# The second half of an MLP by Strassen's products: the sums of inputs and weights move from GpSimd to VectorE, and the split of a pair's weight sums becomes one operation

**Trace summary.** How to read it: one execution, slowest core, us unless ns; L and a number is a source line. 1 busy time by engine, 2 the same in 40 slices (tenths; PEclk the granted TensorE clock), 3 DMA queues, 4 the chain that set the end, 5 groups by cost and what they waited for, 6 DMA issues and landing times.

```text
span 2692.9 us, 44807 instructions
## 1 busy us (share of the span) xinstructions
PE 2550.8 (95%) x16421; PEld 2448.6 (91%) x16421; DVE 1691.1 (63%) x2915; ACT 1092.2 (41%) x2140; POOL 369.6 (14%) x347
## 2 busy tenths in 40 slices
PE   8998997999999999999999899988999999999998
PEld 7998987999999998999999677767999999999998
DVE  5323664576555699988423576764576555599987
ACT  4102334444343354544223455554444443354543
POOL 0000000000000265630000000000000000265620
PEclk9998997999999999999999999999999999999999
DMA  3325542123333423221243212120123333423221
GB/s 124 98 89 138 145 129 78 42 70 104 100 99 101 160 80 112 80 88 47 83 144 94 60 53 74 53 89 25 34 78 104 100 98 102 160 80 112 79 87 65
DMA packets 290074, 246.29 MB, mean 91 GB/s; under 512 B 18504, under 2 KB 270880, under 8 KB 289936
## 3 DMA queue, kind: packets, MB, share of 16 engines
q1 hardware_dynamic: 236504, 191.10, 23.2%
q10 hardware_dynamic: 53432, 53.38, 6.1%
HBM read 175.65 MB, written 68.72 MB: 91 GB/s over the span
## 4 chain that ended last, share of the span: by engine, by line
PE 65%; issue 18%; DVE 10%; ACT 4%; POOL 2%; DMA 1%; SPq 1%; ACTq 0%; DVEq 0%; POOLq 0%
PE PS L572 19%; PE PS L574 18%; PE PS L573 18%; PE PS L1125 3%; PE PS L1158 2%; DVE Y L2446 2%; DVE WL L1896 2%; PE PS L1144 2%; ACT P L1824 1%; DVE DVL L2435 1%; DVE X L1930 1%; DVE Y L1928 1%; PE PS L1077 1%; PE PS L1134 1%; DVE HL L2427 1%
## 5 line engine op out<-in xcount | busy, mean ns | idle before, releaser
L572 PE MATMUL PS<-XH,WH 128*128 128x352 f32 x2736 | 902.5, 330 | 39.3 <-ACT RB L1662 17.6
L574 PE MATMUL PS<-XH,WL 128*128 128x352 f32 x2736 | 883.9, 323 | 0.0
L573 PE MATMUL PS<-XL,WH 128*128 128x352 f32 x2736 | 882.7, 323 | 0.0
L572 PEld LDWEIGHTS PS<-XH,WH 128*128 128x128 f32 x2736 | 518.1, 189 | 50.2 <-ACT RB L1662 22.0
L573 PEld LDWEIGHTS PS<-XL,WH 128*128 128x128 f32 x2736 | 518.9, 190 | 0.0
L574 PEld LDWEIGHTS PS<-XH,WL 128*128 128x128 f32 x2736 | 517.8, 189 | 0.0
L1896 DVE TENSOR_TENSOR WL<-WR,WH 128x1024 fp32r<-128x1024 f32 x180 | 227.3, 1264 | 220.1 <-ACT WH L1270 217.3
L1270 ACT ACTIVATE WH<-WR 128x1024 fp32r<-128x1024 f32 x180 | 190.5, 1058 | 376.7 <-PE PS L574 163.5
L572 PE MATMUL PS<-HH,WH 128*128 128x352 f32 x584 | 189.8, 325 | 1.2 <-DVE HL L2374 0.8
L574 PE MATMUL PS<-HH,WL 128*128 128x352 f32 x584 | 188.7, 323 | 0.0
L573 PE MATMUL PS<-HL,WH 128*128 128x352 f32 x584 | 188.4, 323 | 0.0
(11 more groups left out here) (324 smaller groups left out, 4567.7 us busy)
## 6 DMA issues: line engine op xcount, KB each, us to landing
h_s<-HO SPq DMA_DIRECT2D x192, 176.0 KB, 1.9
WR<-in_w_up SPq DMA_DIRECT2D x64, 512.0 KB, 4.5
WR<-in_w_down SPq DMA_DIRECT2D x64, 512.0 KB, 3.5
STG<-h_s SPq DMA_DIRECT2D x32, 528.0 KB, 5.2
proj_s<-STG ACTq DMA_DIRECT2D x24, 528.0 KB, 2.7
WR<-in_w_in_a SPq DMA_DIRECT2D x24, 512.0 KB, 3.9
SQ<-h_s SPq DMA_DIRECT2D x16, 528.0 KB, 7.0
WR<-in_w_kv SPq DMA_DIRECT2D x16, 512.0 KB, 3.9
```

The costliest lines, as they stand in the source:

```text
L572: pe.matmul(out, lh, rh, start=start, stop=False, skip_group_check=skip)
L573: pe.matmul(out, lh, rl, start=False, stop=False, skip_group_check=skip)
L574: return pe.matmul(out, ll, rh, start=False, stop=stop, skip_group_check=skip)
```

**Timings so far.**

| what | value |
|---|---|
| time, median of 3 | 2693.57 us (2691.88 to 2698.66) |
| profiled execution, its own time | 2694.93 us |
| its span | 2692.9 us |
| busy: TensorE / VectorE / ScalarE / GpSimd | 95% / 63% / 41% / 14% of the span |
| granted TensorE clock, mean over the span | 0.981 of full speed |
| TensorE waiting for ScalarE's copies into RB, 920 to 1190 us | 11.4 us |
| VectorE waiting for GpSimd's sums before DVL, 920 to 1190 us | 15.3 us |
| ScalarE copy of 128x1024, mean | 1.058 us |
| two VectorE additions of 128x352 from PSUM, back to back (at 1028.68 us) | 0.95 us |

**Task.**

```python
D_MODEL = 1024
SEQ = 1024          # and DEC_SEQ = 32 frames of a second group: 1056 columns in all
D_FF = 4 * D_MODEL

def sqrelu_mlp(x, w_up, w_down):
    return jnp.square(jax.nn.relu(x @ w_up)) @ w_down
```

**Change tried.** VectorE now issues `mixes` and `weight_sums` in its own order: the mixes in steps 1 and 2 of a group and the weight sums in each step, after the fourth of the kept products was added. GpSimd has no work left in this half. The four weight sums of a step lie next to each other in the buffers, so that ScalarE splits all four by one copy of 128x1024 and VectorE by one subtraction of 128x1024, instead of four each of 128x256. TensorE's eighth and ninth product trade places, and ScalarE's split of the weights waits for the ninth instead of the eighth.

```diff
         def dv(v, d):
-            return v if v < 3 else 3 + d % 2
+            return v + 1 if v < 3 else 4 * (d % 2)
+        def four(d):
+            return slice(d % 2, d % 2 + 4)
...
                     # TensorE, end of down_quad
+                    pe.wait_ge(st_s, c + 3)
+                    product(bank + 1, summed(3), plain(1, 2), False)
                     pe.wait_ge(st_s, c + 4)
                     product(bank, fixed(1, 1), combined(3), False)
-                    pe.wait_ge(dn_lo, v + 4)
-                    product(bank + 1, summed(3), plain(1, 2), False)
...
                 def dsum_hi(j, d):
                     dn = (d + 1) % 4
-                    for v in (1, 0, 2, 3):
-                        act.wait_ge(dn_sum, first_sum(l, j) + (sum_place(j, d) + (1, 2, 4, 3)[v]))
-                        act.activation(DVH[:, dv(v, dn), :], DVF[:, dv(v, dn), :], ACT.Copy).then_inc(dn_hi, 1)
+                    act.wait_ge(dn_sum, first_sum(l, j) + (sum_place(j, d) + 4))
+                    act.activation(DVH[:, four(dn), :], DVF[:, four(dn), :], ACT.Copy).then_inc(dn_hi, 1)
...
-                        act.wait_ge(st_mm, 9 * q + (base_e + 8))
+                        act.wait_ge(st_mm, 9 * q + (base_e + 9))
                         split_hi(d % 2, 2 * j + (ud // 2 + 1 + d // 2), None)
...
                 # VectorE
+                def mixes(j, odd, kk):
+                    a, c, n = raw_h(j, kk), raw_h(j, kk + 2), first_sum(l, j - 1) + mix_place(j - 1, kk)
...
+                    dve.tensor_tensor(t1, a[:, grp(2)], a[:, grp(1)], ALU.subtract).then_inc(dn_sum, 1)
+                    dve.wait_ge(dn_sum, n + 1)
+                    dve.tensor_tensor(t2, c[:, grp(2)], t1, ALU.subtract).then_inc(dn_sum, 1)
+                    dve.wait_ge(dn_sum, n + 2)
+                    dve.tensor_tensor(t3, a[:, grp(1)], t2, ALU.subtract).then_inc(dn_sum, 1)
+                    dve.tensor_tensor(t4, c[:, grp(1)], t2, ALU.subtract).then_inc(dn_sum, 1)
+                def weight_sums(j, d):
...
+                    dve.tensor_tensor(s1, a21, a22, ALU.add).then_inc(dn_sum, 1)
+                    dve.wait_ge(dn_sum, n + 1)
+                    dve.tensor_tensor(s2, s1, a11, ALU.subtract).then_inc(dn_sum, 1)
+                    dve.wait_ge(dn_sum, n + 2)
+                    dve.tensor_tensor(s4, a12, s2, ALU.subtract).then_inc(dn_sum, 1)
...
+                    dve.tensor_tensor(s3, a21, a11, ALU.subtract).then_inc(dn_sum, 1)
...
                 def dsum_lo(j, d):
                     dn = (d + 1) % 4
-                    dve.wait_ge(dn_sum, first_sum(l, j) + (sum_place(j, d) + 4))
-                    for i, v in enumerate((1, 0, 2, 3)):
-                        dve.wait_ge(dn_hi, 4 * (4 * j + (d - 3)) + (4 * NW * l + i + 1))
-                        dve.tensor_tensor(DVL[:, dv(v, dn), :], DVF[:, dv(v, dn), :], DVH[:, dv(v, dn), :].bitcast(F32), ALU.subtract)\
-                            .then_inc(dn_lo, 1)
+                    dve.wait_ge(dn_hi, 4 * j + (NW * l + d - 2))
+                    dve.tensor_tensor(DVL[:, four(dn), :], DVF[:, four(dn), :], DVH[:, four(dn), :].bitcast(F32), ALU.subtract)\
+                        .then_inc(dn_lo, 1)
...
                         add_kept(4, 1, 2, 0, 5)
+                        if d in (1, 2) and not last:
+                            mixes(j + 1, 1 - odd, d - 1)
+                        if not (last and d == 3):
+                            weight_sums(j, d)
+                        add_bank(7, 1, 0, 7)
                         if not (last and d == 3):
                             dsum_lo(j, d)
-                        add_bank(7, 1, 0, 7)
...
-                        add_bank(8, 1, 1, bank)
-                        add_bank(9, 0, 2, bank + 1, 3)
+                        add_bank(8, 0, 2, bank + 1, 3)
+                        add_bank(9, 1, 1, bank)
...
             # GpSimd
-            def down(l, u0, g0):
...
```

More of the change, by code:

```diff
@@ L967, in down_quad @@
                     q = 4 * j + (d - 4)
-                    e, c, v = 9 * q + (STEPS * l + 9 * NQ), 4 * q + (KEPT * l + 3 * NQ), 4 * q + 4 * NW * l
+                    e, c, v = 9 * q + (STEPS * l + 9 * NQ), 4 * q + (KEPT * l + 3 * NQ), q + (NW * l + 1)
                     hh, hl = inner(odd)
@@ L1007, in down_quad @@
                     pe.wait_ge(st_s, c + 1)
-                    pe.wait_ge(dn_lo, v + 1)
+                    pe.wait_ge(dn_lo, v)
                     if d == 0:
@@ L1012, in down_quad @@
                     product(bank + 2, fixed(0, 1), plain(1, 1), True)
-                    pe.wait_ge(dn_lo, v + 2)
                     if d == 0:
@@ L1017, in down_quad @@
                     pe.wait_ge(st_s, c + 2)
-                    pe.wait_ge(dn_lo, v + 3)
                     product(bank, summed(2), combined(2), False)
@@ L2409, in mlp @@
                 base_e, base_s = STEPS * l + 9 * NQ, KEPT * l + 3 * NQ
+                def mixes(j, odd, kk):
+                    a, c, n = raw_h(j, kk), raw_h(j, kk + 2), first_sum(l, j - 1) + mix_place(j - 1, kk)
+                    t1, t = mixed_raw(odd, kk)
+                    t2, t3, t4 = (t[:, grp(g)] for g in range(NG))
+                    for k in (kk, kk + 2):
+                        dve.wait_ge(sem(f"h_in{k}"), 16 * j + (128 * l + 16))
+                    dve.tensor_tensor(t1, a[:, grp(2)], a[:, grp(1)], ALU.subtract).then_inc(dn_sum, 1)
[5 more added lines that the diff above has]
+                def weight_sums(j, d):
+                    jn, dn, n = j + (d + 1) // 4, (d + 1) % 4, first_sum(l, j) + sum_place(j, d)
+                    dve.wait_ge(sem(f"w_in{dn % 2}"), 32 * jn + (8 * ud + 16 * (dn // 2) + 16))
+                    w = WR[:, dn % 2, :].rearrange("p (k n) -> p k n", k=4)
+                    a11, a12, a21, a22 = (w[:, 2 * k:2 * k + 2, b * P:b * P + P] for b in range(2) for k in range(2))
+                    s1, s2, s3, s4 = (DVF[:, dv(v, dn), :].rearrange("p (k n) -> p k n", k=2) for v in range(4))
+                    if not (isinstance(j, int) and j == 0):
+                        dve.wait_ge(st_mm, 9 * (4 * j + (d - 4)) + (base_e + 5))
+                    dve.tensor_tensor(s1, a21, a22, ALU.add).then_inc(dn_sum, 1)
[3 more added lines that the diff above has]
+                    dve.tensor_tensor(s4, a12, s2, ALU.subtract).then_inc(dn_sum, 1)
+                    if not (isinstance(j, int) and j == 0):
+                        dve.wait_ge(st_mm, 9 * (4 * j + (d - 4)) + (base_e + 6))
+                    dve.tensor_tensor(s3, a21, a11, ALU.subtract).then_inc(dn_sum, 1)
                 def part_lo(j, odd, d, i):
@@ L2482, in mlp @@
                         part_lo(1, 1, d, b)
+                        if b == 0 and d in (1, 2):
+                            mixes(1, 1, d - 1)
                     if d == 3:
+                        for t in range(6):
+                            dve.wait_ge(sem(f"ho{t}"), 256 * (l + 1))
+                        weight_sums(0, 3)
                         dsum_lo(0, 3)
@@ L2721, in _ @@
             boundary("b0")
             token_pow("b0", "x2")
-            down(0, U_MLP0, G_MLP0)
             boundary("b1")
@@ L2752, in _ @@
             token_pow("b2", "x2")
-            down(1, U_MLP1, G_MLP1)
             boundary("b3", False)
```

**Estimate beforehand.** The prediction took VectorE to bound the changed step at 11.7 us, over TensorE's 10.5 and the present 11.0; 0.7 us over 48 steps made about +34 us, giving 2727 us, between 2695 and 2750.

**Effect.** Change in run time: +0.54%.

The changed kernel takes 2711.19 us, the median of five runs (2706.63 to 2713.79), beside 2693.89 us for the kernel before: a ratio over the single runs of 1.0054 with a 95% interval of 1.0038 to 1.0069 (the two medians alone give 1.0064). The profiled execution took 2709.47 us with a span of 2707.7 us, 14.8 us longer than the span before. TensorE was busy 94% of it, VectorE 63%, ScalarE 40%, GpSimd 2%; the granted clock was 0.982.

A forecast was written before the change was run, and what follows sets the result against it.

The forecast's parts named there:

- difference of 0.7 us a step: In the 48 steps of both layers: new step 11.7 us against present 11.0, about +34 us in all.
- present step of 11.0 us: Kernel before: TensorE's 10.5 us for 66 matmuls plus stalls of 11.4 us over a layer's 24 steps, about 11.0 us.
- new step of 11.7: VectorE's operations 11.7 us recorded, less 1.0 overlap, plus 0.3 waits of dependent sums and 0.7 idle: 11.7 us.
- VectorE sets the step: In the changed steps VectorE's 11.7 us exceeds TensorE's 10.5; before, VectorE, 92% busy, came close to setting the step.
- The stretching by GpSimd goes: VectorE's operations on SBUF operands shorten: 744 to 526 ns for 352 columns, 685 ns to about 0.41 us for 256.
- One low part in place of four: On VectorE, four low-part subtractions of the weight sums become one of 1.23 us in each step.
- A new idle time of 0.7 us in each step for ScalarE's copy: After the sums VectorE has one 0.5 us addition, then awaits ScalarE's single copy of about 1.06 us plus signalling.
- Low parts that come late for TensorE: In steps 1 and 2 the mixes push the low parts close to when TensorE needs them; no size given.
- The prediction's other outcome: VectorE overlaps more, ScalarE's round trip hides: step 10.5 us, 23 us of stalls vanish, 2671 us; faster by over 0.3%: 0.15.

**Why the prediction had the sign right and the size wrong.**

The main cause: the two parts of the change, the moved sums and the single split, are remedies for the same cost, the stretching of VectorE's operations by GpSimd, and together they are worth less than the split alone. The low parts of the weight sums, 10.8 us in a group of four steps before, fell to 5.6 by the split alone and to 5.7 by the move alone, and only to 4.9 by both. Four kernels show it in their times:

| | weight sums split in four | split by one operation |
|---|---|---|
| sums on GpSimd | 2694 us (kernel before) | 2666.41 us |
| sums on VectorE | 2693.37 us | 2711.19 us (changed kernel) |

The last two products are exchanged in three of the four, all but the kernel before; with the exchange alone undone, the changed kernel took 2704.90 us. So with the sums on GpSimd the single split gains 28 us, and with the sums on VectorE it loses 18. Moving the sums is free with four splits and costs 45 us with one. The measured loss of 17 us is the gain of 28 less the 45.

Per group of four steps, for the fourth group of the first layer, from its first weight subtraction to the next group's:

| kernel | length, us | VectorE busy | VectorE idle |
|---|---|---|---|
| before | 45.39 | 42.39 | 3.00 |
| changed | 45.74 | 42.40 | 3.34 |
| changed, sums back on GpSimd | 43.07 | 40.04 | 3.03 |
| changed, four splits again | 44.69 | 43.11 | 1.58 |
| changed, input parts put into the gap | 44.71 | 42.31 | 2.40 |

The table shows why the gains do not add. Beside GpSimd the single split takes 2.35 us a group off VectorE's busy time, and the idle time stays (3.00 and 3.03). With the sums on VectorE nothing is stretched any more, so it takes off 0.71 (43.11 to 42.40), and VectorE is idle for 1.76 us more (1.58 to 3.34), because it made the sums itself just before and now waits for ScalarE's one copy of all four.

The step of the prediction that failed is its difference of 0.7 us a step: a present step of 11.0 us, worked out from TensorE, against a new step of 11.7, worked out from VectorE, times 48 steps, +34 us. Over the 48 steps the present one measured 11.15 us and the new one 11.35, a difference of 0.20 us, 9.5 us in all; another 5.2 us came from a place that the prediction did not price. The prediction named the stretching that goes, but never set it against the added sums.

- **VectorE sets the step: right for the changed kernel.** Edits to VectorE's work and order shortened the group (44.71 and 44.69 us of 45.74); changing only ScalarE's order (2710.16 us, 45.72 us a group) or undoing the exchange of the products (2704.90 us, 45.72) left it as it was. With the sums back on GpSimd it no longer holds: TensorE was busy for 42.70 of 43.07 us.
- **The stretching by GpSimd goes: right, and beside the single split worth less than the sums.** By the records of that group, from the kernel with the sums back on GpSimd to the changed one, the additions of ScalarE's kept copies fell from 12.7 to 8.3 us, the weights' low parts from 5.7 to 4.9, the sums' low parts from 5.6 to 4.9, and the inputs' low parts from 9.4 to 7.7: 7.6 us. The sums cost 10.9 us. With the overlap of neighbouring records taken off, VectorE was busy 2.36 us more.
- **One low part in place of four: right, and the gain hidden in the change.** Between the kernel before and the one with the single split and GpSimd's sums, the sums' low parts fell from 10.8 to 5.6 us a group; stretching moved 2.9 us of that onto the other operations, and 2.35 were left. The prediction gave this term 1.23 us a step, about right for the changed kernel, but never weighed it alone.
- **A new idle time of 0.7 us in each step for ScalarE's copy: right to the hundredth (0.70, in each step).** The copy took 1.06 us, with 0.03 us of signalling on either side, and VectorE had an addition of 0.51 to do meanwhile. Splitting in four pieces again closed this gap and brought 2693.37 us; filling it brought 2696.07. Beside the kernel before it is no loss, since it replaced a wait as long: 2.9 us a group for GpSimd before, 2.8 after. The prediction counted it in the new step and left the old wait out of the present one.
- **The present step of 11.0 us: too short.** It was worked out as TensorE's undisturbed 10.5 us plus the waits listed for TensorE, 11.4 us over 24 steps. In the fourth group it was 45.39 / 4 = 11.35: TensorE was busy for 10.75 us of it and waited 0.60. So its own time in these steps was not the undisturbed one, and the listed waits had been averaged over a last group that has no mixes.
- **The new step of 11.7 us: too long.** In the fourth group it measured 45.74 / 4 = 11.43: busy 10.60, for which the prediction had 11.7 - 1.0 = 10.7; the copy's gap 0.70; and 0.13 of other waits in place of 0.3. Besides, the prediction counted the mixes in all 48 steps, but the last group of a layer has none and took 41.06 us, 10.27 a step. In the fourth group, which has them, the forecast 0.7 us a step became 0.09.
- **Low parts that come late for TensorE: not seen.** All waits listed for TensorE in the first layer's steps of the changed kernel, 18.2 us, were for ScalarE's copies of kept products (11.4 us before).
- **Not foreseen: the time ahead of the first step.** GpSimd had made the first four sums early, beside the preceding products. VectorE makes them after its last copy of group 0, then waits for ScalarE's copy of them, which also goes ahead of ScalarE's weight split and first kept copy; TensorE stands still for 2.5 us. The interval grew by 2.6 us a layer; with these sums made earlier it fell back to 12.85 us (13.06 before) and the kernel took 2703.35 us. This is 5.2 of the 14.7 us by which the profile grew. The standstill also cost clock: in the ten layers of the profiled runs that have it (2.2 to 2.5 us), the granted clock fell to 0.50 right behind it in seven; in the six layers without it, it stayed at 1.00 there. In the changed kernel it fell in the second layer alone, whose first group took 47.95 us against 46.42 in the first.
- **The prediction's other outcome, 2671 us with TensorE at its own pace and 23 us of stalls gone:** the price was about right, the way to it was not. With the single split and the sums left on GpSimd the kernel took 2666 us, TensorE waited 2.2 us a layer for kept copies, and the 48 steps were 20.8 us shorter than before. The rest of the gain lies in stretches that no edit touches and is left open.

The Trainium skill, in "SBUF — State Buffer", section "Who interferes with whom", says that a VectorE instruction with two SBUF inputs contends with a GpSimd instruction that reads SBUF, and that one with at most one SBUF input, outside its modes that use both ports, does not. The trace agrees: 744 against 522 ns for additions from SBUF, 511 and 515 for those from PSUM.

The Trainium skill, in "GPSIMD Engine Reference", section "4.1 Engine selection", sends elementwise additions to VectorE and calls GpSimd about twice as slow with two inputs. For the operation by itself the trace agrees (0.73 us or more on GpSimd for 128x256, 0.42 on VectorE). For this kernel the measurement decides the other way: the slower engine had the time, and the move cost 45 us with the single split and gained nothing with four.

**What to carry to other kernels.**

Before work moves to the engine that sets the pace, weigh what that engine pays against what it is rid of, by its own cycle over a whole period (start of one landmark to the next), not by the listed waits of another engine. Work out the old period and the new one by the same engine. Where a change has several parts, give each its own sum and run it alone: here the split alone gained 28 us, the move alone nothing, and both together lost 17, because both shortened the same stretched operations. An operation that is split over two engines loses its merged form's gain when its inputs come last on the engine that must wait; look for other work to lie between, and for what used to run early beside the previous stage.

**What the runs showed of the hardware that was not expected.**

Relief at one operation came back as stretching at others. With GpSimd making the same sums, merging four subtractions into one took 5.2 us a group off VectorE, but the kept additions rose from 731 to 796 ns, and one input subtraction of 128x1056 took 2015 ns, 1251 with GpSimd at rest: it seems that GpSimd's sums now met other operations.

A stretched operation often took two to three times its own time while GpSimd was at work. In the kernel before, 20 of the first layer's 96 kept additions took 0.95 to 1.15 us beside 0.52; four low parts of 128x256 took 1.43 us undisturbed, and 2.9 to 4.4 us in 10 of 24 steps.

A short standstill of TensorE can halve its clock. Where it stood still for 2.2 to 2.5 us at the first step, the clock granted behind it was 0.50 for about 3 us in seven cases of ten (0.57, 0.50, 0.50 and 0.72 in the first four microseconds from 2363.18 us in the changed kernel); where it did not stand still, in none of six.

TensorE's listed waits were a poor measure of what it lost: in the fourth group of the changed kernel they come to 2.7 us, while the group took 45.74 us and the undisturbed pace of 126 matmuls in 20 us gives 41.9 for its 264, a loss of 3.8.
